# Forty filler products on TensorE around the end of a differential attention, and one subtraction moved from GpSimd to VectorE

**Profiler page.** How to read it: one execution, slowest core, us unless ns; L and a number is a source line. 1 busy time by engine, 2 the same in 40 slices (tenths; PEclk the granted TensorE clock), 3 DMA queues, 4 the chain that set the end, 5 groups by cost and what they waited for, 6 DMA issues and landing times.

```text
span 2815.2 us, 49345 instructions
## 1 busy us (share of the span) xinstructions
PE 2718.3 (97%) x19483; PEld 2338.8 (83%) x19483; DVE 1960.8 (70%) x3036; ACT 1235.9 (44%) x2061; POOL 402.9 (14%) x504
## 2 busy tenths in 40 slices
PE   8999888999999999999999999999999999999998
PEld 7855777887888778888889999899998866799997
DVE  4587653666777445555359888798897876498886
ACT  3355443233333233222256455564564265464553
POOL 1000110112000111011121111211112300211111
PEclk8899999999999999999999999999999999999999
DMA  6331000673223555556437767477673310277673
GB/s 238 116 102 61 2 3 27 216 230 127 98 91 101 164 167 176 190 196 191 132 89 182 176 169 188 123 180 183 170 183 114 109 36 30 69 183 184 172 179 92
DMA packets 133114, 382.82 MB, mean 136 GB/s; under 512 B 16432, under 2 KB 26416, under 8 KB 132784
## 3 DMA queue, kind: packets, MB, share of 16 engines
q1 hardware_dynamic: 82480, 256.22, 27.6%
q0 software_dynamic: 50432, 123.76, 20.0%
HBM read 376.77 MB, written 2.10 MB: 135 GB/s over the span
## 4 chain that ended last, share of the span: by engine, by line
PE 82%; DVE 9%; ACT 3%; issue 2%; DMA 1%; POOL 1%; POOLq 0%; DVEq 0%; SPq 0%; ACTq 0%
PE psum L2594 12%; PE psum L2595 12%; PE psum L2596 12%; PE psum L2746 9%; PE psum L2748 8%; PE psum L2747 8%; DVE w_lo L1712 2%; PE psum L2862 1%; DMA stage<-in_up 1%; PE psum L2864 1%; PE psum L2863 1%; PE psum L3365 1%; PE psum L3376 1%; PE psum L2669 1%; PE psum L2609 1%
## 5 line engine op out<-in xcount | busy, mean ns | idle before, releaser
L1569 DVE TENSOR_TENSOR w_lo<-stage,w_hi 128x1024 fp32r<-128x1024 f32 (+2 forms) x261 | 297.6, 1141 | 334.4 <-ACT w_hi L935 334.3
L935 ACT ACTIVATE w_hi<-stage 128x1024 fp32r<-128x1024 f32 (+2 forms) x261 | 258.5, 991 | 515.3 <-PE psum L2596 466.7
L2594 PE MATMUL psum<-h_hi,w_hi 128*128 128x512 f32 (+1 forms) x1064 | 417.9, 393 | 3.3 <-DVE w_lo L1569 2.4
L2595 PE MATMUL psum<-h_lo,w_hi 128*128 128x512 f32 (+1 forms) x1064 | 416.2, 391 | 0.0
L2596 PE MATMUL psum<-h_hi,w_lo 128*128 128x512 f32 (+1 forms) x1064 | 416.1, 391 | 0.0
L2746 PE MATMUL psum<-h_hi,w_hi 128*128 128x256 f32 x960 | 269.8, 281 | 3.6 <-DVE w_lo L1712 3.6
L2748 PE MATMUL psum<-h_hi,w_lo 128*128 128x256 f32 x960 | 268.8, 280 | 0.0
L2747 PE MATMUL psum<-h_lo,w_hi 128*128 128x256 f32 x960 | 268.5, 280 | 0.0
L1048 ACT ACTIVATE w_hi<-stage 128x1024 fp32r<-128x1024 f32 (+1 forms) x192 | 193.0, 1005 | 163.6 <-PE psum L2748 138.2
L2746 PE MATMUL psum<-hid_hi,w_hi 128*128 128x256 f32 x840 | 239.0, 285 | 15.0 <-DVE hid_lo L1819 10.0
L1712 DVE TENSOR_TENSOR w_lo<-stage,w_hi 128x1024 fp32r<-128x1024 f32 (+1 forms) x192 | 221.2, 1152 | 33.7 <-ACT w_hi L1048 32.0
(11 more groups left out here) (521 smaller groups left out, 6345.8 us busy)
## 6 DMA issues: line engine op xcount, KB each, us to landing
stage<-in_up SPq DMA_DIRECT2D x208, 512.0 KB, 4.1
mod_w<-in_mod_w POOLq DMA_DIRECT2D x144, 512.0 KB, 3.9
stage<-in_up POOLq DMA_DIRECT2D x120, 256.0 KB, 4.4
stage<-in_down SPq DMA_DIRECT2D x40, 512.0 KB, 4.0
stage<-in_down SPq DMA_DIRECT2D x48, 384.0 KB, 3.6
mod_w<-in_up SPq DMA_DIRECT2D x60, 256.0 KB, 4.0
stage<-in_down SPq DMA_DIRECT2D x32, 448.0 KB, 3.4
stage<-in_w_in SPq DMA_DIRECT2D x24, 512.0 KB, 3.3
```

The costliest lines, as they stand in the source:

```text
L935: act.activation(w_hi[:, c % 2, 0:kt * cols], stage[:, at % NSTAGE, 0:kt * cols], ACT.Copy).then_inc(hi_done, 1)
L1569: dve.tensor_tensor(w_lo[:, c % 2, 0:kt * cols], stage[:, place[c] % NSTAGE, 0:kt * cols], w_hi[:, c % 2, 0:kt * cols].bitcast(F32), ALU.s ...
L2594: pe.matmul(dst, wh[:, n], a_hi[:, k], start=start and n == 0, stop=False)
L2595: pe.matmul(dst, wh[:, n], a_lo[:, k], start=False, stop=False)
```

**Old kernel.**

- median of 3 runs: 2806.99 us (2801.59, 2806.99, 2813.28)
- the profiled execution's own time: 2816.91 us
- its span in the profile: 2815.2 us
- TensorE busy, share of the span: 97%
- mean granted TensorE clock: 0.982
- attention loop, step 28 to the third output tile: about 2362 to 2408 us from the start

**Computes.**

```python
sc = jnp.einsum('bqhcd,bkhcd->bhcqk', qb, k)
p = jax.nn.softmax(sc, axis=-1)
a = p[:, :, 0] - lam_full * p[:, :, 1]
o = jnp.einsum('bhqk,bkhe->bqhe', a, v)
...
o = rms_norm(o, subln_g) * (1 - lam_init)
return o.reshape(b, s, d) @ w_o
```

**Patch.** A function `fill(count)` issues `count` products of the identity with 256 columns of the constants into PSUM bank 5, which nobody reads; both operands are fp32, as in L2603. They stand:

- at the end of steps 29, 30 and 31 of the loop, 4 each, and of steps 32, 33 and 34, 2 each;
- after the last head's products with the values, 2;
- after "spread" 0, "spread" 1, "out" 0 and "out" 1, 2 each;
- after the last "out", ahead of the third output tile, 12.

That is 12 + 6 + 2 + 8 + 12 = 40. No filler has a wait of its own, and TensorE takes its instructions in order. Besides, the low part of the last head (7) is subtracted by VectorE, after its `norm_o(7)`, instead of by GpSimd, and `first_out(7)` waits for VectorE's semaphore.

```diff
-            for h in range(1, DIFF_HEADS, 2):
+            for h in range(1, DIFF_HEADS - 1, 2):
                 pool.wait_ge(ohi_done, h + 1)
...
-                                ("norm", 5), ("norm", 6), ("low", 6), ("norm", 7)):
+                                ("norm", 5), ("norm", 6), ("low", 6), ("norm", 7), ("low", 7)):
...
+                def fill(count):
+
+                    for _ in range(count):
+                        pe.matmul(psum[:, 5, 0:256], ident, cst[:, 0:256], start=True, stop=True)
...
-                        if k % 2:
+                        if k % 2 and k < KD - 1:
                             pe.wait_ge(olo_pool, k // 2 + 1)
                         else:
-                            pe.wait_ge(olo_done, k // 2 + 1)
+                            pe.wait_ge(olo_done, (k + 1) // 2 + 1)
...
+                    if m >= M - 3:
+                        fill(4 if m < M else 2)
                 for kt in range(TT):
                     weigh(DIFF_HEADS - 1, kt)
+                fill(2)
                 for step, h in (("sum", 6), ("spread", 0), ("spread", 1), ("sum", 7), ("out", 0), ("spread", 2), ("out", 1),
                                 ("spread", 3), ("out", 2), ("spread", 4), ("out", 3), ("spread", 5), ("out", 4),
                                 ("spread", 6), ("out", 5), ("spread", 7), ("out", 6), ("out", 7)):
                     {"sum": sum_o, "spread": spread_o, "out": first_out}[step](h)
+                    if h < 2:
+                        fill(2)
+                fill(12)
```

**Predicted.** TensorE, busy 97% of the span, was taken to bound the kernel. 17.2 - 0.7 - 0.3 - 1.9 - 1.7 - 0.6 = +12.0 us gave 2807.0 + 12.0 = 2819.0 us, 0.43% slower; range 2805 to 2830, the forecast's own 2815 to 2823.

**After the run.** About level: a run takes 0.46% more time than it did.

The median went from 2805.0 to 2820.1 us over 15 runs of each, 15.1 us more; the ratio on record is 1.0046, with a 95% interval of 1.003 to 1.0063, which is 12.9 us more, 8.4 to 17.7. (One run of the changed kernel took 9366 us and is left out of the ratio.) The prediction was 12.0 us more, 0.43%. The change costs time: the whole interval lies above 1. It also lies on both sides of the 0.5% that the prediction took for the least that a measurement can tell; here less could be told.

A forecast was written before the change was run, and what follows sets the result against it.

The forecast's parts named there:

- TensorE is the clock of the stretch: Steps 29 on: TensorE's instructions follow almost without a gap, so fillers cost full time except in waits; steps 29 to 31: 5.2 us.
- that credit: Loop, step 33: TensorE late by itself, so fillers fill the 0.68 us wait ahead of the transposes; credit 0.7 us.
- The price: Every filler: 0.43 us of TensorE's time, taken from distances of fp32 products with the values; forty make 17.2 us.
- The dear rival: All fillers: 0.54 us each, so the sum grows to +16.4 us, 2823.4 us, slower by 0.58%; chance 0.14.
- the cheap one: All fillers: 0.115 us each as split products, 4.6 us in all, giving 2806.9 us, no change; chance 0.06.
- The pause at the third tile: Between last "out" and third tile: pause of 1.93 us covers 1.9 of twelve fillers' 5.2 us; 3.3 stand in the way.
- The clock: Third tile's first nine products: fillers keep TensorE busy until it starts, so the whole 1.7 us lost to low clock returns.
- No clock to win ahead of it: The 28 fillers ahead of the last "out": granted clock 1.00 there, so no lost clock to give back.
- The rival on the other side: Between 2369 and 2406 us: clock falls in unprofiled runs, fillers win back up to 37 us, 2782 us; chance 0.04.
- the prediction's last sign of being wrong: Ahead of the third tile: prediction wrong if a clock below 1.00 shows there in either kernel.
- Carried to the end: After the third tile: TensorE runs without a gap, so nothing gives the +12.0 us back.
- the 43.0 us named as growing to 55: From block 30's scores to the third tile's tenth product: 43.0 us before, about 55 after.

The follow-up runs named there:

- e5: The change with all forty fillers reading split operands (high parts of q and k) instead of fp32 constants; ratio to the kernel before 1.0002.
- e1: The change without any fillers, only the last head's low part moved to VectorE; stretch to the fourth tile 0.61 us shorter than the kernel before.
- e3: The change with only the 28 fillers ahead of the last "out", low part back on GpSimd; ratio to the kernel before 1.0028.
- e4: The change with only four fillers, all ahead of the third tile, and the low part on VectorE; ratio to the kernel before 0.9999.
- e2: The change with only the twelve fillers ahead of the third tile, low part back on GpSimd; stretch to the fourth tile 1.53 us longer than before.
- e8: e4 plus 14 split products of 256 columns between the first block's small fp32 products; ratio to the kernel before 0.9988.
- e6: The change with every group of fillers doubled, 80 in all; ratio to the kernel before 1.011.

**Why the prediction was right.**

- *TensorE is the clock of the stretch.* The 12 fillers of steps 29 to 31 added 5.1 us of their 5.2, and VectorE waited longer for the scores. In the loop only the 0.68 us ahead of the transposes of step 33 gave cover, as credited. The working behind that credit was wrong without harm: step 33 transposes block 30, whose scores come 1.7 us later and not 3.4, and by then 14 fillers are in, 6.0 us and not 4.3; the wait is filled all the more.
- *The price.* The two fillers of step 32 push the transposes behind them by 0.86 us (2373.03 to 2373.89), 0.43 us a filler, which is what was taken. The last group seems cheaper, 4.99 us from 2409.30 to the third tile's first product at 2414.29, which is 0.416 a filler (the 0.42 in the expectations). But its 24 records span 5.34 us and the last lasts 0.38, so they start 0.216 us apart, the last at 2414.26; the third tile's first product is recorded 0.03 us behind it and the second 0.41 us later, where 0.23 is normal. So the twelve take 5.2 us and run past the mark. The dear rival (0.54) is out, and so is the cheap one for these operands: e5's records start 0.12 us apart, and with them the change costs nothing. The rule of the Trainium skill named in the prediction (TensorE: Matmul & The Clock Gate, Back-to-back issue gap), 0.109 us by the estimate there, is near e5's 0.12 and far from the change's 0.43. The Trainium skill (FP8 and Floating Point Precision, TensorE Precision Notes) says that true fp32 takes four passes through the array; 0.43 against 0.12 is 3.6 times, near to that.
- *The pause at the third tile.* 1.93 us without fillers (1.93 in e1, 1.92 in e3), and no longer with the few of e4 (1.92) or the cheap ones of e5 (1.94). So twelve were too many: by 3.1 us up to the recorded start of the third tile, by 3.3 with 0.43 us for each. Four were enough.
- *The clock.* Credited 1.7 us. The table has 1.5 because its mark ahead of the third tile comes early; e4, at full clock behind the same pause, is 1.6 us faster to the tenth product than before (2.18 against 3.76). The three profiles without fillers ahead of the third tile (before, e1, e3) all have the fall there, the seven with them (the change, e2, e4 to e8) have none. The step was right in place and size; only where in the tile the clock falls varies (e1, e3), and with it what the tenth product shows.
- *No clock to win ahead of it.* In the stretch, the profiles of before, e1, e2 and e4, which have none of the 28 fillers, show no fall ahead of the third tile, and e3, which has just these, is slower. The rival on the other side is out. (Far ahead of the stretch the clock does fall in both kernels: 0.61 in the mean of 60 to 95 us before, 0.97 in that of 250 to 600 us after. Read by its words alone, the prediction's last sign of being wrong came true; it was meant for the stretch.)
- *Carried to the end.* In e6 the time grows by about what the stretch grows, within a wide interval.

That the measured median, 2820.1 us, lies 1.1 us from the forecast 2819.0 is partly luck: the kernel before came out at 2805.0 over 15 runs where three had given 2807.0. The test is the table: each place came out within about 0.2 us of its term.

One statement needs mending: the 43.0 us named as growing to 55 were counted from the scores of block 30, behind the first group of fillers. From there it is 52.9 us; counted from the sums ahead of it, 44.0 grew to 55.7.

**What to carry to other kernels.**

A filler on the engine that bounds the kernel costs its full time unless it stands in a pause that the trace shows; so first measure the pause, then fill it and no more. Here four fillers held the clock as well as twelve, and the other 28 stood in front of work that was waiting; even of the cheap kind they cost 2 us there. Where a filler is wanted, take cheap operands: in e5's profile twelve fillers of split operands held the clock at the third tile as well, at 0.12 us each against 0.43. And compare profiles within the changed stretch, between marks on both sides of it, before comparing spans.

**What the runs showed of the hardware that was not expected.**

The clock also fell where the trace shows no pause of TensorE. This is the window of 60 to 95 us, in the first block, of the kernel before (columns as in the earlier trace rows):

```profile
60.00:95.00 35.00, 35.00 (x141) 30.96 (x141) 9.67 (x20) 5.86 (x12) 1.06 (x2) 0.61 0.23 76
```

And the same window of the kernel after:

```profile
60.00:95.00 35.00, 35.00 (x211) 28.81 (x211) 15.47 (x31) 10.06 (x19) 2.12 (x4) 1.00 0.37 121
```

TensorE is busy for all 35 us in both. In the first its clock is 0.61 on average (0.50, the lower level, from 60 to 85 us), and 141 records are made instead of 211. The code there is the same; when the clock fell, TensorE was making three split products of 512 columns in turn with eight fp32 records of 32 columns. These are the fall in the windows of the kernel before (length, TensorE's busy us and records, clock, DMA share, GB/s) and its timeline there:

```profile
58.00:60.00 2.00, 2.00 (x17) 1.00 0.00 0
60.00:62.00 2.00, 2.00 (x8) 0.50 0.00 0
...
59.25 1.06 PE L2837 MATMUL psum<-kx,turned_n 128*128 128x32 f32 x8
60.12 0.78 PE L2862 MATMUL psum<-h_hi,w_hi 128*128 128x512 f32 x1
```

Of the eight profiles up to e6, three show it (before, e2 and e6, each with 0.61), five don't; why it falls in some and not in others stays open. A share of 0.39 of 35 us is 13.7 us of clock, an estimate. In time, the same product behind that part (a third product of a split, L2596) starts at 97.68 us before and at 86.06 us after, 11.6 us earlier, which is as much as the whole effect of the change. It hides the change in the two profiled spans: the kernel after reached the sums of step 29 at 2360.87 us, 7.1 us earlier than the kernel before (2368.01), lost 11.65 in the stretch, and needed 3.8 us less from the fourth tile to the end; that is the +0.7 us between the spans. The largest single loss of that lead on the way to 7.1 us is one pause: ahead of 2023.04 us TensorE stood idle for 4.65 us in the profile of the kernel after, and for 0.36 ahead of the same product before; the profile names nothing that it waited for. The last part, from the fourth tile to the end, varies from 395.8 to 401.0 us in these eight profiles without regard to the fillers; its cause stays open.
